# State-space tables of a two-layer trunk: built two at a TensorE visit, at other half slabs

## What was changed

The visits fall from 16 to 8: at 38 + 12v PE does the tables 2v and 2v+1 one after the other, so the last visit stands at 122 and not at 123. DVE's parts of table 0 begin at slot 30, of an odd table k at 29 + 6k, of an even one at 31 + 6k (35, 43, 47, 55, 59, ...): the first of a pair five slots behind the visit, the second nine. The stores of a table (`et_d`, `ca_d`) leave the slot of the sum and stand seven slots behind DVE's first part, behind new waits of ACT for both writers. The K sums of a visit at V stand in slots V+4 and V+6, the last one in 127. POOL's code and SP's loads are unchanged.

```diff
--- before.py
+++ after.py
@@ -353,8 +353,10 @@
         OUT_ORDER = (2, 3, 0, 1)
         TAB_CHUNKS = (4, 5, 6, 7)
         FACTOR_T, STORE_T = 16, 26
-        DVE_T = [32 + 6 * k - 2 for k in range(16)]
-        CHUNK_T = [32 + 6 * k + 1 for k in range(16)]
+        VISIT_T = [30 + 12 * v + 8 for v in range(8)]
+        DVE_T = [30 + 6 * k - 1 if k % 2 else 30 + 6 * k + (k > 0) for k in range(16)]
+        STORE_TABLE_T = [t + 7 for t in DVE_T]
+        SUM_T = [min(VISIT_T[k // 2] + 4 + 2 * (k % 2), 127) for k in range(16)]
         SIN_T = 11
         X8_T, SCAN_T, Y_T = 25, 39, 53
         SWAP_T = (49, 51, 52)
@@ -851,9 +853,11 @@
             def s5_tables(t):
                 if t == FACTOR_T:
                     s5_factors()
-                if t in CHUNK_T:
-                    assert p.n["at"] == at_before_tab + CHUNK_T.index(t)
-                    s5_chunk(CHUNK_T.index(t))
+                if t in VISIT_T:
+                    v = VISIT_T.index(t)
+                    assert p.n["at"] == at_before_tab + 2 * v
+                    s5_chunk(2 * v)
+                    s5_chunk(2 * v + 1)
 
             for u in range(4):
                 def after(i, u=u):
@@ -1548,23 +1552,25 @@
                 if t - 4 == FACTOR_T:
                     act.wait_ge(lo_ready, S_END[0])
                     at_copy(lambda bank: [(fput, bank)])
-                if t - 4 not in CHUNK_T:
-                    return
-                k = CHUNK_T.index(t - 4)
-                b = k % 2
-                n = p.n["at"]
-                act.wait_ge(*((k_out, 32 * k) if k else (ksb_zero, 1)))
-                act.wait_ge(at_full, n + 1)
-                act.activation(ksb[:, 112:240], at[2 * 2 * GC:P, n % 2, 0:GW], ACT.Copy).then_inc(k_part, 1)
-                p.bump("at")
-                act.dma_start(et_d[:, 2 * k:2 * k + 2].rearrange("p q r w -> p (q r w)"),
-                              etab[:, b].rearrange("p q r w -> p (q r w)")).then_inc(et_out[b], 16)
-                for r in range(2):
-                    act.dma_start(ca_d[r, :, 2 * k:2 * k + 2], cz[b][:, :, r, GC:]).then_inc(ca_out[b], 16)
-                act.wait_ge(k_sum, k + 1)
-                for q in range(2):
-                    act.dma_start(k_d.rearrange("c (s k q) w -> k q s c w", s=2, q=2)[k, q],
-                                  ksb[2 * GC * q:2 * GC * (q + 1), :]).then_inc(k_out, 16)
+                if t in STORE_TABLE_T:
+                    k = STORE_TABLE_T.index(t)
+                    b = k % 2
+                    act.wait_ge(s5_re, k + 1)
+                    act.wait_ge(s5_im, k + 1)
+                    act.dma_start(et_d[:, 2 * k:2 * k + 2].rearrange("p q r w -> p (q r w)"),
+                                  etab[:, b].rearrange("p q r w -> p (q r w)")).then_inc(et_out[b], 16)
+                    for r in range(2):
+                        act.dma_start(ca_d[r, :, 2 * k:2 * k + 2], cz[b][:, :, r, GC:]).then_inc(ca_out[b], 16)
+                for k in (k for k in range(16) if SUM_T[k] == t):
+                    n = p.n["at"]
+                    act.wait_ge(*((k_out, 32 * k) if k else (ksb_zero, 1)))
+                    act.wait_ge(at_full, n + 1)
+                    act.activation(ksb[:, 112:240], at[2 * 2 * GC:P, n % 2, 0:GW], ACT.Copy).then_inc(k_part, 1)
+                    p.bump("at")
+                    act.wait_ge(k_sum, k + 1)
+                    for q in range(2):
+                        act.dma_start(k_d.rearrange("c (s k q) w -> k q s c w", s=2, q=2)[k, q],
+                                      ksb[2 * GC * q:2 * GC * (q + 1), :]).then_inc(k_out, 16)
 
             for u in range(4):
                 def slot(i, u=u):
@@ -2168,8 +2174,7 @@
 
             def re_tables(t):
 
-                if t - 4 in CHUNK_T:
-                    k = CHUNK_T.index(t - 4)
+                for k in (k for k in range(16) if SUM_T[k] == t):
                     n = at_before_tab + k
                     dve.wait_ge(k_part, k + 1)
                     dve.tensor_tensor(ksb[:, 112:240], at[0:2 * 2 * GC, n % 2, 0:GW], ksb[:, 112:240],
```

## What the kernel has to compute

```python
def sq_relu_mlp(xn, w1, w2):
    return jnp.square(jax.nn.relu(xn @ w1)) @ w2

# s5_mixer, 64 groups of 16 channels, 64 complex states each
a_bar = jnp.exp(lam * step)
b_bar = ((a_bar - 1.0) / lam)[..., None] * lax.complex(b_re, b_im)
bu = jnp.einsum('blgc,gpc->blgp', uf, b_bar)
states = associative_scan(combine, (a_seq, bu_b), axis=0)
y = jnp.einsum('blgp,gcp->blgc', states, c_mat).real + d_skip * uf
```

## The kernel as it stood

| | |
|---|---|
| median of 3 runs | 2365.22 us (2364.89 to 2366.28) |
| the profiled execution | 2366.67 us |
| its span, first to last instruction | 2364.8 us |
| mean granted TensorE clock | 0.999 |
| PE busy | 2352.0 us |
| table stage (16 visits) | 1025.65 to 1286.2 us |

### One profiled run, no edit

One profiled execution on the slowest core, in us unless ns is written; L12 is line 12 of the kernel. 1 busy time (PEld: TensorE's weight loads), 2 busy tenths in 40 slices (PEclk: granted clock), 3 DMA queues, 4 the chain that ended last, 5 costly groups with the idle time before them and its releaser, 6 DMA issues.

```text
span 2364.8 us, 30981 instructions
## 1 busy us (share of the span) xinstructions
PE 2352.0 (99%) x12302; PEld 1989.0 (84%) x12302; DVE 1727.7 (73%) x2138; ACT 1264.9 (53%) x1661; POOL 362.1 (15%) x470
## 2 busy tenths in 40 slices
PE   9999999999999999999999999999999999999998
PEld 7888888889888888888888888889888888888887
DVE  5546554556688888788888647566688888888887
ACT  7544445546655555544445445556656555655554
POOL 0033120002781000145443100000000000000001
PEclk9999999999999999999999999999999999999999
DMA  9755565564756655587777968954656656656653
GB/s 355 266 176 183 176 210 173 169 186 154 232 179 203 212 180 185 195 241 244 255 248 226 279 232 243 291 196 146 212 178 218 203 175 221 199 177 197 213 160 142
DMA packets 342240, 492.63 MB, mean 208 GB/s; under 512 B 19512, under 2 KB 185248, under 8 KB 341968
## 3 DMA queue, kind: packets, MB, share of 16 engines
q1 hardware_dynamic: 316800, 464.04, 61.1%
q0 software_dynamic: 4032, 14.02, 1.9%
q10 hardware_dynamic: 21264, 12.59, 1.7%
HBM read 475.72 MB, written 19.08 MB: 209 GB/s over the span
## 4 chain that ended last, share of the span: by engine, by line
PE 94%; DVE 3%; ACT 1%; issue 1%; DMA 0%; ACTq 0%; SPq 0%; DVEq 0%
PE acc L1239 14%; PE acc L726 13%; PE acc L728 13%; PE acc L727 13%; PE acc L1248 7%; PE acc L1164 4%; PE acc L1278 3%; PE acc L1279 3%; PE acc L1277 3%; PE acc L1172 2%; PE at L1219 2%; PE at L1221 2%; PE at L1222 2%; PE at L813 2%; DVE wlo L2089 2%; PE tp L789 1%
## 5 line engine op out<-in xcount | busy, mean ns | idle before, releaser
L2089 DVE TENSOR_TENSOR wlo<-raw,whi 128x1024 fp32r<-128x1024 f32 x456 | 596.6, 1315 | 389.5 <-ACT whi L1447 386.6
L1447 ACT ACTIVATE whi<-raw 128x1024 fp32r<-128x1024 f32 x472 | 496.6, 1059 | 464.9 <-PE acc L728 301.5
L1836 ACT ACTIVATE whi<-raw 128x1024 fp32r<-128x1024 f32 x264 | 275.6, 1056 | 320.0 <-PE acc L1248 165.3
L2558 DVE TENSOR_TENSOR wlo<-raw,whi 128x1024 fp32r<-128x1024 f32 x280 | 339.4, 1222 | 104.7 <-ACT whi L1836 98.9
L1239 PE MATMUL acc<-x,whi 128*128 128x512 f32 x1408 | 334.6, 390 | 0.0
L1239 PEld LDWEIGHTS acc<-x,whi 128*128 128x128 f32 x1408 | 261.5, 188 | 52.5
L726 PE MATMUL acc<-whi,yt_hi 128*128 128x512 f32 x704 | 278.8, 396 | 0.7 <-DVE h L2137 0.5
L728 PE MATMUL acc<-whi,yt_lo 128*128 128x512 f32 x704 | 274.4, 390 | 0.0
L727 PE MATMUL acc<-wlo,yt_hi 128*128 128x512 f32 x704 | 274.1, 389 | 0.0
L2993 POOL TENSOR_TENSOR arena<-arena 128x32 f32<-128x32 f32 (+5 forms) x275 | 204.2, 743 | 414.6 <-DMA arena<-fp_d 280.3
L726 PE MATMUL acc<-whi,x 128*128 128x512 f32 x672 | 265.8, 396 | 0.0
(11 more groups left out here) (279 smaller groups left out, 3617.0 us busy)
## 6 DMA issues: line engine op xcount, KB each, us to landing
raw<-in_mlp_w SPq DMA_DIRECT2D x212, 1024.0 KB, 5.7
raw<-in_ab_w_in SPq DMA_DIRECT2D x56, 1024.0 KB, 5.0
arena<-in_mlp_w SPq DMA_DIRECT2D x72, 512.0 KB, 4.9
raw<-in_cd_w_in SPq DMA_DIRECT2D x32, 1024.0 KB, 6.2
raw<-in_ab_w_out SPq DMA_DIRECT2D x16, 1024.0 KB, 5.0
raw<-in_cd_w_out SPq DMA_DIRECT2D x16, 1024.0 KB, 6.9
raw<-in_xa_wkv SPq DMA_DIRECT2D x14, 1024.0 KB, 11.8
raw<-in_xa_wq SPq DMA_DIRECT2D x16, 512.0 KB, 4.9
```

What stands on the lines that cost most here:

```text
L1447: act.activation(split_weights(whi, kind, p.n["half"] + i), half_weights(raw, kind, i), ACT.Copy)\
L1836: act.activation(split_weights(whi, kind, p.n["half"]), half_weights(raw, kind, i), ACT.Copy)\
L2089: dve.tensor_tensor(split_weights(wlo, kind, n), half_weights(raw, kind, i), split_weights(whi, kind, n).bitcast(F32), ALU.subtract).then_ ...
L2558: dve.tensor_tensor(split_weights(wlo, kind, n), half_weights(raw, kind, i), split_weights(whi, kind, n).bitcast(F32), ALU.subtract).then_ ...
```

## Timing with the edit

The edit cost 0.62% of the run time.

The kernel after takes 2380.44 us (median of 6 runs, 2378.81 to 2382.24) where the kernel before took 2365.14 us beside it: **1.0062 times as long, 95% interval 1.0052 to 1.0072**, 15.3 us more (forecast: 2377 us). The profiled execution took 2382.0 us and has a span of 2380.1 us (before: 2366.67 and 2364.8).

What follows compares the result with a forecast made beforehand. The table stage was taken as bound by PE, with DVE and ACT close behind; -2.8 (visits) - 2.2 (old waits) + 17 (new waits) = +12 us gave a median of 2377 us, range 2362 to 2387 us.

Steps and rivals of the forecast that it cites:

- The visits: PE, table stage: eight visits fewer, 0.78 us for two tables against 0.56 for one; 2.8 us saved.
- the old waits: PE's three waits for DVE in the table stage of the kernel before, put at 2.2 us with restarts.
- A K sum blocks both engines: DVE and ACT: 4.2 us from a sum's start to the next low part done, 1.73 us more with squares.
- The sum of the new waits: PE behind visits, from K sums and parts at other slots: 18.9 us, 20 with restarts, taken as 17.
- part 0 beside GpSimd: DVE's part 0 of a table: 1.00 to 1.72 us, taken as 1.36.
- the landing of the K stores: K stores land 0 to 7.2 us after their issue; a second sum may wait for it.
- The step that failed at 120: Behind visit 110: DVE's add of slot 121 done at 27.7 against 25.3 at opening 120, a PE wait of 2.4 us.
- the mid price: DVE's part 0 of a table taken at 1.36 us, from a range of 1.00 to 1.72.
- Change 3 at 0: Table stores moved behind waits for their writers on ACT: 0 us, or 0.5 us a visit if issues are slow.
- A: Lead holds at the openings, waits about as large as now: -2.8 us alone, 2362.4 us; chance 0.16.
- B: No PE waits at all, if a sum's block is under some 2.5 us: 2360.2 us; chance 0.07.
- C: POOL slows the whole stretch behind a visit: low parts 1.61, part 0 1.72 us, 2386 us; chance 0.12.

Runs made afterwards that it cites:

- the sums apart and GpSimd out: Kernel after with a visit's K sums at V+5 and V+11 (last two 126, 127) and GpSimd's table work removed: 2362.39 us, no PE waits.
- late K stores: K stores and their wait two half slabs behind the sum, second K buffer: on after 2362.44 us, sums moved apart 2361.95, visits one half slab later 2361.97.
- without GpSimd: Kernel after without GpSimd's table work, imaginary table halves zeroed once and never built: 2370.82 us.
- with the sums apart: Kernel after with a visit's K sums five and eleven half slabs behind it, last two in 126 and 127, not four and six: 2369.31 us.
- the visits later: Kernel after with all visits but the last one half slab later, their DVE parts, stores and sums with them: 2370.86 us.
- two K buffers: Kernel after with a second K buffer used by turns, nothing else moved: 2379.40 us.
- the wait without issue: Kernel after with two K buffers and K stores issued two half slabs later, but ACT waiting for DVE's sum in the sum's own half slab: 2373.72 us.
- the table stores at the sum: Kernel after with a table's three stores back in the slot of its sum, without waits for their writers: 2400.65 us.

## Looking back

### Why the prediction was right, and where it was not

**The visits: right.** 0.78 us for two tables, and the gain can be seen once nothing waits: 4.96 us with the old waits, by the kernel with the sums apart and GpSimd out, and 2.1 to 2.5 us of the 2.8 for the visits alone, by the kernels with late K stores.

**A K sum blocks both engines: right, and the waits hang on it.** I priced the block at 4.2 us and 1.73 more with squares; behind visit 38 it measured 6.4 and 6.0 us against 5.9. What I had not asked is what in the block could be taken out without moving any work. ACT's wait for the sum is no work, and moving it two slots, with the issues behind it and a second buffer, gave back all 18 us; the wait alone is worth 11.3. The block is not the only thing that the waits need: they also shrink to 7.3 us without GpSimd and to 5.4 with the sums apart.

**The sum of the new waits: about right, in part by luck.** Worked out 18.9 us and 20 with restarts, taken 17; measured 15.2 of waits, 1.3 of restarts and 3.9 of half-speed clock, 20.4 us against the stage without waits. By visits (predicted, measured):

| visit (half slabs) | predicted | measured |
|---|---|---|
| 38 (45 to 48) | 5.2 | 4.4 |
| 50 (56) | 1.2 | 1.4 |
| 62 (72), 86 (93, 96) | 1.5, 2.2 | 0.5, 0.9 |
| 74 (80), 98 (104) | 0.5, 0.5 | 1.7, 2.1 |
| 110 (117, 120) | 3.4, 2.4 | 4.1, 0 |
| 122 (128) | 2 | 0 |

The places that were worse than worked out (56, 80, 104, 117) add 3.7 us, the others fall short by 7.5, and 3.9 us of half-speed clock, which stood in no sum, fill that gap.

Terms mis-sized: part 0 beside GpSimd (2.6 us behind visit 110, 1.7 behind 74, for 1.36), and the landing of the K stores. I had 0 to 7.2 us for it; in the six waits of ACT that such a landing ended it was 3.3 to 8.3 from the issue to the next copy, the longest at visit 98 (issue at 1221.35, copy at 1229.62 after a wait of 3.58) and the shortest at visit 122, where I took the late end and so a wait of 2 us that did not come:

```profile
1303.70 1.20 ACTq L1572 DMA_DIRECT2D k_d<-arena  x2
...
1306.96 0.27 ACT L1568 ACTIVATE arena<-at 64x128 f32<-64x128 f32 x1 [0.95 <-DMA k_d<-arena]
```

The step that failed at 120 has two terms. I gave PE 8.3 us from its start at 117 to opening 120 (25.3 less 17.0); it took 10.6 (1277.61 to 1288.23), 2.3 of them half-speed clock. And I gave DVE 10.7 us from the head's low part for 117 to the end of slot 121's add; with GpSimd done it took 9.2 (1277.46 to 1286.68). So the add was ready 1.5 us before PE wanted it and not 2.4 after:

```profile
1285.28 1.40 DVE L2143 SCALAR_TENSOR_TENSOR h<-acc,rstd,h 128x512 f32<-128x512 f32 x2
...
1288.23 0.39 PE L728 MATMUL acc<-whi,yt_hi 128*128 128x512 f32 x1
```

At 72 and 96 I took the mid price where GpSimd was already done: part 0 of the next table took 1.0 us there (1133.77 to 1134.73, ahead of opening 72).

**Change 3 at 0: right as a price, wrong as a reading.** No row of ACT in after waits for a table's writers. But "0" said that this part does nothing, and undoing it costs 20.2 us: it is what keeps the change at 15 us. I had looked at who waits behind the stores, and not at who waits for them to land.

**The rivals.** A and B needed a shorter block; it was as long as priced. C had the right culprit for the sizes (the stage loses 12.5 us without GpSimd) but not throughout: low parts were 1.26 us in the mean, not 1.61. The clock was in no rival: without its 3.9 us the waits and restarts are 16.5, near the 17 that I had taken.

### What to carry to other kernels

Where an in-order queue waits for another engine only to send a result away, put the wait and the issue later in that queue: the work behind it is what the other engine will need next, and two engines that wait for each other by turns lose far more than the operation costs (here one wait without work, 11.3 us; with the issues and the buffer, 18 us). Price work that is moved by the chain through both queues and against the lead at each opening, and count again from each place where the bound engine has stood still or run slower. Stores that free a buffer early decide when its next writer starts, so their place counts even where nobody seems to wait for them.

### What the runs showed of the hardware

TensorE's granted clock fell to its lower level (0.50 to 0.52 in the windows over after) at waits of the table stage, with matmuls at the upper level before them: after waits of 2.13 and 4.10 us in the kernel after, 2.44 us with the visits later, 3.62 us with two K buffers, 2.85 us with the wait without issue, and 2.26, 3.13, 3.88, 4.32 and 4.54 us with the table stores at the sum. It did not at one of 2.16 us with two K buffers, of 2.21 us with GpSimd out or of 2.32 us with the table stores at the sum, so below 2.4 us a wait's length alone did not tell. In the stage it cost 1.5 to 2.9 us each time, in matmuls of 512 columns at 0.43 us each in place of 0.23. The wait of 4.1 us so cost 6.4.
